# Two-layer decoder with eight experts: embedding product moved ahead of the dense stage, first gate on the raw residual, another order of turn sizes, query products over both token tiles

### What is the reference?

```python
h = x
for i in range(2):
    h = h + (mla_mixer if i == 0 else sb_mixer)(h, ...)   # the two attentions
    hn = rmsnorm(h, norm_ffn[i])
    h = h + (dense_swiglu(hn, w_ffn_gu, w_ffn_down) if i == 0
             else moe_swiglu(hn, w_router, w_exp_gu, w_exp_down))
    gate = jax.nn.sigmoid(rmsnorm(h, norm_ple[i]) @ w_ple_gate[i])   # 1024 x 1024
    h = h + gate * (p[i] @ w_ple_up[i])                              # 256 x 1024
    if i == 0:
        kv = rmsnorm(h, norm_kv_shared) @ w_kv_shared                # shared K and V

def sb_mixer(h, shared_k, shared_v, norm_attn, w_q, w_o):
    q = rmsnorm(h, norm_attn) @ w_q                                  # 1024 x 1024
    ...

def moe_swiglu(x, w_router, w_gu, w_down):
    logits = x @ w_router
    top_vals, top_idx = lax.top_k(logits, 2)
    gates = softmax(top_vals)
    for e in range(8):
        g, u = split(x @ w_gu[e])                                    # 1024 x 5632
        y = y + combine[:, e:e + 1] * ((silu(g) * u) @ w_down[e])    # 2816 x 1024
```

### What was edited?

- The embedding's product of layer 0 (`ple_up`) is made on TensorE right after the first attention's output projection, around the turning of the second tile for the second norm; ScalarE copies it to `hs`. It was made after the dense stage and read from PSUM.
- For the third norm the residual itself is turned (`turn_residual`), the gain is applied on the turned tile, and the reciprocal root becomes the `scale` of the sigmoid.
- The gate's product takes k-steps 6 and 7 as plain float32 (`gate_plain`) and 0 to 5 in three passes of split parts (`gate_parts`). The three weight units needed for that are split after the dense ones, with the same three split buffers.
- The turns of two tiles are the second, fifth and seventh; they were the third, sixth and eighth.
- The query products of layer 1 take columns 2 to 7 for both token tiles in one matmul; before, each tile had its own.
- The transfer of the second embedding's weights also waits for the first gate's update of both tiles. Hunks left out below rename a semaphore, give `sig0` another place in memory, move `turn_residual`'s definition and shift counts that are waited for.

```diff
--- before.py
+++ after.py
@@ -48,8 +48,8 @@
 NF = FF // P
 E = 8
 SLOTS = 96
-TILES = (3, 3, 2, 3, 3, 2, 3, 2)
-TURN_RANK = (0, 1, 5, 2, 3, 6, 4, 7)
+TILES = (3, 2, 3, 3, 2, 3, 2, 3)
+TURN_RANK = (0, 5, 1, 2, 6, 3, 7, 4)
 FIRST = E - 1
 PINNED = 1024.0
 GROUPS = ((0, 8), (8, 8), (16, 6))
@@ -68,7 +68,7 @@
 def ring_plan():
 
     order = [("a_in", u) for u in range(3)] + [("q_up", 0), ("q_up", 1), ("kv_up", 0)]
-    order += [("a_out", u) for u in range(2)]
+    order += [("a_out", u) for u in range(2)] + [("ple_up0", 0)]
     def swiglu(gu, down):
         units = []
         for g in range(NG):
@@ -78,7 +78,7 @@
         return units + [(down, NG - 1)]
 
     order += swiglu("ffn_gu", "ffn_down")
-    order += [("ple_up0", 0)] + [("ple_gate0", u) for u in range(4)]
+    order += [("ple_gate0", u) for u in range(4)]
     order += [("kv_shared", u) for u in range(2)] + [("q_b", u) for u in range(4)]
     order += [("o_b", u) for u in range(4)]
     front = len(order)
@@ -214,10 +214,13 @@
     dense_parts = ExitStack()
     dn_high = sb("dn_high", [P, KD, T], F32R, dense_parts)
     dn_low = sb("dn_low", [P, KD, T], F32R, dense_parts)
-    d_silu = sb("d_silu", [P, 2, T], F32, dense_parts)
-    d_h = sb("d_h", [P, 2, T], F32, dense_parts)
-    d_high = sb("d_high", [P, 2, T], F32R, dense_parts)
-    d_low = sb("d_low", [P, 2, T], F32R, dense_parts)
+    products = ExitStack()
+    d_silu = sb("d_silu", [P, 2, T], F32, products)
+    d_h = sb("d_h", [P, 2, T], F32, products)
+    d_high = sb("d_high", [P, 2, T], F32R, products)
+    d_low = sb("d_low", [P, 2, T], F32R, products)
+    products.close()
+    sig0 = sb("sig0", [P, NT, D], F32, dense_parts)
     dense_parts.close()
 
     ph.close()
...
@@ -338,11 +338,11 @@
         return w.rearrange("(k p) (s n) -> p k s n", p=P, s=2)[:, k0:k0 + 4, :, g * GW:(g + 1) * GW]
 
     DENSE = place[("ffn_gu", 0)]
-    DENSE_END = DENSE + DENSE_UNITS
+    SPLIT_END = DENSE + DENSE_UNITS + 3
 
     def raw_free(pos):
 
-        if DENSE <= pos < DENSE_END:
+        if DENSE <= pos < SPLIT_END:
             return low_done, pos - DENSE + 1
         return released(*order[pos])
 
@@ -411,7 +411,7 @@
 
         return {
             "a_in": (a_ready, NT), "q_up": (q_done, NT), "kv_up": (kv_done, NT), "a_out": (a_out_ready, NT),
-            "ffn_gu": (d_gu if u % 2 else d_gu_half, u // 2 + 1), "ffn_down": (d_down, u + 1), "ple_gate0": (gate_ready, NT),
+            "ffn_gu": (d_gu if u % 2 else d_gu_half, u // 2 + 1), "ffn_down": (d_down, u + 1) if u < NG - 1 else (d_sum_ready, NT), "ple_gate0": (gate_ready, NT),
             "ple_up0": (up_ready, NT), "kv_shared": (v_ready, NT), "q_b": (qB_ready, 4), "o_b": (o_b_ready, NT),
         }[name]
 
@@ -479,6 +479,7 @@
                     sp_.wait_ge(e_used, n * EUNITS + c)
                 expert_dma(sp_, kind, name, g, u, e_of(i))
 
+        sp_.wait_ge(h_updated, 3 * NT)
         sp_.dma_start(up1[:], rows(a["w_ple_up"][1], 0, 2)).then_inc(up1_in, 16)
         for k in range(1, KD):
             sp_.wait_ge(*released(*order[44 + k]))
...
@@ -709,6 +710,10 @@
         norm(1)
         act.preload_act_table(ACT.Silu)
         highs(dn_high, 0)
+        for t in range(NT):
+            act.wait_ge(up_ready, t + 1)
+            for half in range(2):
+                act.copy(hs[:, t, half * 512:(half + 1) * 512], ps[:, 2 * t + half, :]).then_inc(up_done, 1)
 
         for g in range(NG):
             if g:
@@ -727,13 +732,26 @@
                 act.copy(d_high[:, f, :], d_h[:, f, :]).then_inc(d_high_done, 1)
             if g < NG - 1:
                 high(3 * g + 4)
+        high(3 * NG)
+        high(3 * NG + 1)
         load_ln_exp()
-        norm(2)
+        for t in range(NT):
+            act.wait_ge(h_updated, 2 + t + 1)
+            act.wait_ge(sq_done, NT * 2 + t)
+            act.activation(junk[:], h[:, t, :], ACT.Square, accum_out=sumsq[:, 2, t:t + 1]).then_inc(sq_done, 1)
+            for half, (c0, c1) in enumerate(((0, 4), (4, 6))):
+                act.wait_ge(hnT_done, 4 + 2 * t + half + 1)
+                tok = slice(t * P, (t + 1) * P)
+                act.copy(dn_high[:, c0:c1, tok], hnT[:, c0:c1, tok]).then_inc(hn_high_done, 1)
+            rsqrt_seed(r_norm(2, t), rstd[:, 2, t:t + 1])
+            if t == 0:
+                high(3 * NG + 2)
         act.preload_act_table(ACT.Sigmoid)
 
         for t in range(NT):
             act.wait_ge(gate_ready, t + 1)
-            act.activation(sig0[:, t, :], banks(4 + 2 * t, 6 + 2 * t), ACT.Sigmoid).then_inc(sig_done, 1)
+            act.wait_ge(hs_done, 2 * NT + t + 1)
+            act.activation(sig0[:, t, :], banks(4 + 2 * t, 6 + 2 * t), ACT.Sigmoid, scale=rstd[:, 2, t:t + 1]).then_inc(sig_done, 1)
             load_ln_exp()
             norm_tile(3, t)
             if t == 0:
...
@@ -1132,13 +1150,52 @@
                 dve.tensor_tensor(d_low[:, f, :], d_h[:, f, :], d_high[:, f, :].bitcast(F32), ALU.subtract).then_inc(d_low_done, 1)
             if g < NG - 1:
                 low(3 * g + 4)
-        norm(2, G_PLE, add_to_h(d_sum_ready))
+        low(3 * NG)
+        low(3 * NG + 1)
+        add_dense = add_to_h(d_sum_ready)
+
+        def residual_turned(t):
+
+            for half in range(2):
+                dve.wait_ge(hT_done, 4 * 2 + 2 * t + half + 1)
+                src = ps[:, norm_bank(2, t) + half, :].rearrange("p (c n) -> p c n", c=4)
+                g = bc(gainT[:, G_PLE + 4 * half:G_PLE + 4 * half + 4].unsqueeze(2), [P, 4, P])
+                dve.tensor_tensor(hnT[:, 4 * half:4 * half + 4, t * P:(t + 1) * P], src, g, ALU.mult).then_inc(hnT_done, 1)
+
+        def residual_low(t):
+
+            for half, (c0, c1) in enumerate(((0, 4), (4, 6))):
+                dve.wait_ge(hn_high_done, 4 + 2 * t + half + 1)
+                at = (slice(None), slice(c0, c1), slice(t * P, (t + 1) * P))
+                dve.tensor_tensor(dn_low[at], hnT[at], dn_high[at].bitcast(F32), ALU.subtract).then_inc(hn_low_done, 1)
+
+        def residual_mean(t):
+            dve.wait_ge(sq_done, NT * 2 + t + 1)
+            means(r_norm(2, t), ((sumsq[:, 2, t:t + 1], D),))
+
+        def residual_root(t):
+            r = rstd[:, 2, t:t + 1]
+            if t:
+                dve.wait_ge(hs_done, 2 * NT + t)
+            dve.tensor_tensor(r, r, correction(r_norm(2, t), r), ALU.mult).then_inc(hs_done, 1)
+
+        add_dense(0)
+        residual_turned(0)
+        add_dense(1)
+        residual_low(0)
+        residual_mean(0)
+        residual_turned(1)
+        low(3 * NG + 2)
+        residual_root(0)
+        residual_low(1)
+        residual_mean(1)
+        residual_root(1)
 
         def gated_input(t):
 
-            dve.wait_ge(up_ready, t + 1)
+            dve.wait_ge(up_done, 2 * t + 2)
             dve.wait_ge(sig_done, t + 1)
-            link(dve.tensor_tensor(sig0[:, t, :], sig0[:, t, :], banks(2 * t, 2 * t + 2), ALU.mult))
+            link(dve.tensor_tensor(sig0[:, t, :], sig0[:, t, :], hs[:, t, :], ALU.mult))
             dve.tensor_tensor(h[:, t, :], h[:, t, :], sig0[:, t, :], ALU.add).then_inc(h_updated, 1)
 
         norm(3, G_ATTN_B, gated_input, hnT, G_KVS, early=True)
...
@@ -1587,7 +1644,21 @@
         project_tile("a_out", 1, 2, oTA, 4, a_out_ready, k1=3)
         turn_tile(1, 0)
         project_tile("a_out", 1, 2, oTA, 4, a_out_ready, k0=3)
+
+        def ple_up(t):
+
+            pe.wait_ge(h_updated, t + 1)
+            w = view(place[("ple_up0", 0)], 2, D)
+            for half in range(2):
+                for c in range(2):
+                    ins = pe.matmul(ps[:, 2 * t + half, :], pT[:, 0, c, t * P:(t + 1) * P], w[:, c, half * 512:(half + 1) * 512],
+                                    start=(c == 0), stop=(c == 1))
+            ins.then_inc(up_ready, 1)
+
+        wait_unit(place[("ple_up0", 0)])
+        ple_up(0)
         turn_tile(1, 1)
+        ple_up(1)
         wait_turned(1, 1)
 
         def passes3(out, high_l, low_l, high_r, low_r, first, last):
@@ -1621,6 +1692,8 @@
         def d_down_part(i, g):
             pe.wait_ge(low_done, i + 1)
             wh, wl = parts(i, 2, D)
+            if g == 0:
+                pe.wait_ge(up_done, 2 * NT)
             def product(f, t, last=False):
                 tok = slice(t * P, (t + 1) * P)
                 for half in range(2):
@@ -1642,32 +1715,54 @@
                     product(1, t, last=True).then_inc(d_sum_ready, 1)
 
 
-        for i, (name, u) in enumerate(order[DENSE:DENSE_END]):
+        for i, (name, u) in enumerate(order[DENSE:DENSE + DENSE_UNITS]):
             if name == "ffn_gu":
                 d_gate_up(i, u % 2, u // 2)
             else:
                 d_down_part(i, u)
 
-        def ple_up(i, w, t):
-
+        def turn_residual(k, t):
+
+            pe.wait_ge(h_updated, (2 if k == 2 else 6) + t + 1)
             for half in range(2):
-                for c in range(2):
```

(92 more changed lines are left out.)

### What does the profiler show before the change?

The page is one execution under the profiler, slowest core; times in us unless marked ns, Lnnn a source line. Parts: engine busy times, 40 slices in busy tenths (PEclk is TensorE's granted clock), DMA queues, the critical chain, the costliest instruction groups (busy, mean ns, idle before and its releaser), DMA issues.

```text
span 1158.5 us, 21225 instructions
## 1 busy us (share of the span) xinstructions
PE 1109.2 (96%) x9509; PEld 606.6 (52%) x9510; DVE 301.7 (26%) x529; ACT 224.0 (19%) x350; POOL 9.4 (1%) x53
## 2 busy tenths in 40 slices
PE   7887999999999899999999999999999999999968
PEld 5556999998578545344334343343344343353426
DVE  4664544453322615001100110100201100100143
ACT  2352444443222612000000000000100000000033
POOL 3000000000000000000000000000000000000000
PEclk9978999999999999999999999999999999999989
DMA  9805556554142308999999999999999999999971
GB/s 329 300 1 182 185 181 191 197 177 162 36 182 74 145 1 353 404 382 323 380 370 357 414 418 420 418 418 420 417 419 353 417 419 419 417 419 419 417 292 38
DMA packets 114025, 343.63 MB, mean 297 GB/s; under 512 B 7757, under 2 KB 30858, under 8 KB 113930
## 3 DMA queue, kind: packets, MB, share of 16 engines
q1 hardware_dynamic: 113930, 342.22, 76.2%
HBM read 341.15 MB, written 1.05 MB: 295 GB/s over the span
## 4 chain that ended last, share of the span: by engine, by line
PE 91%; DVE 4%; DMA 2%; SPq 1%; ACT 1%; issue 1%; DVEq 0%; ACTq 0%
PE ps L1867 35%; PE ps L1918 12%; PE ps L1595 6%; PE ps L1596 6%; PE ps L1597 6%; PE ps L1579 6%; PE ps L1923 4%; PE ps L1715 3%; DMA wring<-in_w_exp_down 2%; PE ps L1891 1%; SPq L380 1%; PE ps L1936 1%; PE ps L1846 1%; PE ps L1470 1%; PE ps L1492 1%; PE ps L1471 1%
## 5 line engine op out<-in xcount | busy, mean ns | idle before, releaser
L1867 PE MATMUL ps<-wring,xg 128*32 128x512 f32 (+1 forms) x4704 | 418.3, 503 | 1.5 <-DVE e_h L1311 1.5
L1867 PEld LDWEIGHTS ps<-wring,xg 128*32 128x32 f32 x4704 | 156.3, 110 | 242.8 <-issue 198.7
L1918 PE MATMUL ps<-wring,ehT 128*32 128x512 f32 x1408 | 169.7, 602 | 7.1 <-DMA wring<-in_w_exp_down 6.5
L1595 PE MATMUL ps<-dn_high,w_high 128*128 128x256 f32 x352 | 100.7, 286 | 2.5 <-DVE dn_low L1115 2.5
L1918 PEld LDWEIGHTS ps<-wring,ehT 128*32 128x32 f32 x1408 | 45.8, 111 | 105.4 <-issue 94.1
L1596 PE MATMUL ps<-dn_low,w_high 128*128 128x256 f32 x352 | 100.5, 286 | 0.0
L1597 PE MATMUL ps<-dn_high,w_low 128*128 128x256 f32 x352 | 100.5, 285 | 0.0
L1106 DVE TENSOR_TENSOR w_low<-ring,w_high 128x2048 fp32r<-128x2048 f32 x33 | 75.5, 2292 | 58.4 <-ACT w_high L694 58.4
L811 ACT COPY ehT<-ps 128x384 f32<-128x384 f32 (+1 forms) x24 | 10.5, 438 | 373.2 <-PE ps L1891 266.9
L1323 DVE COPY ehT<-ps 128x384 f32<-128x384 f32 (+3 forms) x24 | 10.8, 450 | 269.5 <-PE ps L1891 198.1
L1595 PEld LDWEIGHTS ps<-dn_high,w_high 128*128 128x128 f32 x352 | 68.5, 195 | 3.3 <-DVE dn_low L1115 2.9
(11 more groups left out here) (296 smaller groups left out, 972.2 us busy)
## 6 DMA issues: line engine op xcount, KB each, us to landing
wring<-in_w_exp_gu SPq DMA_DIRECT2D x128, 1024.0 KB, 16.0
wring<-in_w_exp_down SPq DMA_DIRECT2D x88, 1024.0 KB, 14.5
wring<-in_w_exp_gu SPq DMA_DIRECT2D x64, 768.0 KB, 14.2
ring<-in_w_ffn_gu SPq DMA_DIRECT2D x44, 512.0 KB, 4.9
ring<-in_w_ffn_down SPq DMA_DIRECT2D x11, 1024.0 KB, 4.9
ring<-in_w_ple_gate SPq DMA_DIRECT2D x4, 1024.0 KB, 4.9
ring<-in_w_q_b SPq DMA_DIRECT2D x4, 1024.0 KB, 5.0
ring<-in_w_o_b SPq DMA_DIRECT2D x4, 1024.0 KB, 6.3
```

The costliest lines, as they stand in the source:

```text
L1595: pe.matmul(out, high_l, high_r, start=first, stop=False)
L1867: return pe.matmul(ps[32 * quarter:32 * quarter + 32, bank, c0:c0 + 2 * nf * P], xg[:, member(n), k, 32 * b:32 * b + 32], w[:, :, f * P:(f ...
L1918: ins = pe.matmul(ps[32 * q:32 * q + 32, 3, :], turned(g, 2 * u + r, b, nb), w[:, r, half * 512:(half + 1) * 512], start=(g == 0 and u == ...
```

### What were the times without the change?

| | |
|---|---|
| time, median of 3 runs | 1161.89 us (1158.97 to 1163.2) |
| the profiled execution's own time | 1160.59 us |
| its span in the profile | 1158.5 us, mean granted TensorE clock 0.985 |
| busy: PE, PEld | 1109.2 us (96%), 606.6 us (52%) |
| busy: DVE, ACT, POOL | 301.7 us (26%), 224.0 us (19%), 9.4 us (1%) |
| transfers | 343.63 MB, mean 297 GB/s |
| chain that ended last | PE 91%, DVE 4%, DMA 2%, SPq 1%, ACT 1%, issue 1% |
| costliest lines of the chain | L1867 (expert gate-up) 35%, L1918 and L1923 (expert down) 12% and 4%, L1595 to L1597 (split passes) 6% each, L1579 (plain projections) 6% |

### Faster or slower?

Change in run time: -1.5%.

| | before | after |
|---|---|---|
| time, median (4 runs each, same chip) | 1162.16 us (1158.97 to 1163.2) | 1143.91 us (1141.5 to 1147.74) |
| ratio, 95% interval | | 0.9851 (0.9816 to 0.9885) |
| span of the profiled execution, granted TensorE clock | 1158.5 us, 0.985 | 1140.8 us, 0.991 |

A forecast was written before the change was run, and what follows sets the result against it. TensorE was taken to bound the kernel nearly everywhere (91% of the chain of waits); gains of 2.5 us (dense stage's first norm), 8 us (third norm and gate) and 9 us (experts) sum to 19.5 us, so 1142 us, range 1134 to 1151.

The forecast's parts named there:

- the norm ahead of the dense stage: First norm of the dense stage: embedding's products fill TensorE's wait and the clock stays up, 2 to 3 us gained.
- the gate of layer 0: Third norm and gate: products leave the path (6.9 us), split passes give 4 us, about 3 us waiting; net 8 us.
- the experts: Expert stage: the new order of turns gains 10 us, less 1 us for the longer last combination; 9 us in the sum.
- Turns: Experts: a two-tile turn second recovers some 15 us of transfer time, the last turn no longer starves; gain 10 us.
- The embedding's products leaving the path after the dense stage: Third norm and gate: the embedding's two products, 6.9 us, leave TensorE's path.
- Split passes in the gate: Gate: twelve of sixteen k-steps take 1.4 us instead of 1.72, giving 4 us; VectorE's extra splits, TensorE waits about 3 us.
- Query products: Query products: the same columns in half as many instructions, gaining nothing.

### Why was the prediction right in its sum, and wrong in a step of it?

The forecast was 1142 us (1134 to 1151) from 1161.9 us, as a sum of 2.5 us at the norm ahead of the dense stage, 8 us at the gate of layer 0 and 9 us in the experts. Measured were 1143.9 us.

**The main cause is a pair of independent gains of like size.** With the new order of turns alone, in the old kernel, the time went from 1161.4 to 1154.2 us (0.9937 of the time), 7.2 us; with the new front alone and the old order of turns it was 1151.2 us (0.9900 of the time), 11.4 us. Together they give 0.9851; the product of the two ratios is 0.9838, inside the interval. In the traces the order's share is 8.8 us of 17.7.

**Turns: right in cause and size, wrong in how one sentence put it.** The forecast said that three-tile turns hold the transfers back early on, that a two-tile turn second gets some 15 us of transfer time back, and that the last turn then no longer starves. It put the reason as TensorE consuming less than the transfers bring; in the traces the short turn has TensorE use a unit up sooner, and so free its room sooner. From 550 to 640 us the queue of transfers waited 67.8 us for room before and 14.2 us after, and the transfers rose from 369 to 418 GB/s. The last expert weights landed 13.5 us earlier, counted from the first gate-up product. The wait of 6.07 us for the last turn's down weights shrank to 1.01 us, and the stage from the first gate-up product to the last scattering shortened from 674.1 to 664.1 us (672.9 us with the new front and the old order, so 8.8 us belong to the order). That the last turn now has three tiles is not why: with the two-tile turns third, sixth and seventh, and three tiles last, the kernel took 1158.3 us, and with an early two-tile turn and two tiles last 1141.2 us. TensorE makes the same number of expert products in each order (4704 gate-up and 1848 down); after the last scattering the changed kernel takes 32.0 us against 31.5 us, where the forecast had 1 us for this. From 640 to 820 us of the old kernel the queue waited 30.2 us for room in 180 us, and the transfers held 418 to 419 GB/s. The Trainium skill (DMA: Bandwidth & Descriptors, section Where 436 GB/s comes from) has 425 GB/s for a 16 MB load and calls that near the rate of the fabric; by that, little was left to gain above the 418 of this trace.

**The norm ahead of the dense stage: right.** 2 to 3 us were forecast and 2.0 us came: with the embedding's products in the wait, the granted clock from 102 to 110 us is 1.00 where it was 0.68.

**The embedding's products leaving the path after the dense stage: the step that failed.** The forecast took their 6.9 us in full as time won and had no term for what they covered. In the old kernel they stood beside the third norm's chain of addition, squares, root and scaling on VectorE and ScalarE. With the products moved and that norm left as it was, TensorE sat idle 1.78 us and 4.42 us, and dense stage and gate together took 227.2 us against 227.7 us before: 0.5 us, the 2.0 us of the dense stage's clock included. With the raw residual turned as well, and the root applied in the sigmoid's scale, it was 220.0 us. So the shorter chain is worth 7.1 us once the products are out of its way (1.7 us of it the clock: eight plain products took 5.39 us behind the longer wait and 3.70 us behind the shorter), and the two together, without those 2.0 us, 5.7 us in place of 6.9; a wait of 0.95 us for the turned residual is left. Moving the products alone is worth almost nothing; whether the turned residual gains anything while the products still stand there was not run.

**Split passes in the gate: right in size, partly by luck.** The forecast had 4 us for the passes (1.4 us for a k-step in place of 1.72 us, which the trace shows) less 3 us of waiting for VectorE's extra splits: 1 us net. With all k-steps plain, the gate ended 220.0 us after the start of the dense products, with the splits 219.0 us: 1.0 us, and the time did not move (1144.9 us). But the cost is not all waiting. The splits (4.49 us on VectorE directly ahead of its addition) keep TensorE idle for 1.18 us more, and in the changed kernel's trace the clock falls behind that wait, so that eight plain products take 5.40 us instead of 3.70 us: 2.9 us together. The forecast had no clock in this term. In an execution of the same front whose clock stayed up, the splits were worth 2.8 us.

**Query products: not quite nothing.** They were forecast to gain nothing, as the columns stay the same. From the end of the gate to the first key sums it took 50.1 us before and 49.4 us in an execution with the new front, both with the clock up behind the wait for the second tile (the 32 key products there took 3.84 us in both). In the changed kernel's trace it took 51.0 us: there the same 32 products took 5.47 us. So at the same clock the new form is 0.7 us shorter, and the clock cost 1.6 us.

**Of the sum:** the gate gained 6.7 us (5.7 and 1.0) where 8 were forecast, the dense stage 2.0 for 2.5, the experts 8.3 (8.8 less 0.5) for 9. That makes 17.0 of 17.7 us between the two traces. The other 0.7 us is -0.9 up to the key sums, +0.4 up to the first gate-up product and +1.2 in the first 192 gate-up products (20.78 us instead of 22.00 us). These three are mostly the clock behind short waits, with no term in the forecast, and largely chance: with only the gate's splits left out, those 192 products took 22.27 us, and in three other executions with the whole new front 20.78 us. That the gains and losses of the clock nearly cancel between these two traces is luck.

### What carries over to other kernels?

Before work is moved out of the critical engine's path, look at what it covers: list the chain on the other engines that runs beside it, and shorten that chain in the same step. Where a ring feeds a stage whose steps differ in length, put a short one as soon as the ring is full: total work and total bytes stay the same, but the room that is freed early decides when the last bytes land. Look out for two short ones in a row later on; here that, with a long turn last, cost 6.0 us against the same front with the old order (678.9 us for the stage in place of 672.9 us). A faster form of a product is worth its saving less what its preparation delays on the engine that also stands in the chain, and less what the clock does behind that delay. Before a difference of 2 us between two traces is put down to an edit, compare the granted clock behind each short wait in both.

### What did the runs show of the hardware?

- Waits of 1.18 us and 0.94 us of TensorE, with eight transposes between them, were followed by a lowered clock in some executions and not in others of the same front: granted 0.83 from 292 to 302 us in the changed kernel and 1.00 in the run with an early two-tile turn and a two-tile last one. Eight plain products behind the waits took 5.40 us and 3.70 us. A wait of 2.14 us, for the second tile of the fourth norm, stands in all eight traces: behind it the 32 key products took 5.47 us in four of them and 3.84 us in the other four. Together this moved the start of the experts by 3.2 us between two runs whose front has the same code. The Trainium skill (TensorE: Matmul & The Clock Gate, Part 1) says that the number of slow matmuls at a kernel's start varies from run to run of one kernel; these traces show the same of waits in the middle of one.
- A plain float32 product of 256 columns takes as long as two of 128: one block of query columns for both tiles took 3.57 us before (32 instructions of 128 columns, 0.11 us each: 14.29 us for 128) and 3.46 to 3.56 us after (16 of 256 columns, 0.22 us each: 6.91 to 7.12 us for 32).
- Transfers of expert weights ran at 418 to 419 GB/s for 180 us on end (640 to 820 us of the kernel before); from 550 to 640 us, where their queue waited 67.8 us for room in the ring, they ran at 369 GB/s.
